# W_out split one chunk earlier, its first projections inside the last chunk, and new orders in the prelude, the router and the expert tables

**Trace summary.** One profiled execution on the slowest core, in us unless ns is written; L12 is line 12 of the kernel. 1 busy time (PEld: TensorE's weight loads), 2 busy tenths in 40 slices (PEclk: granted clock), 3 DMA queues, 4 the chain that ended last, 5 costly groups with the idle time before them and its releaser, 6 DMA issues. The chain is left out here.

```text
span 1966.3 us, 29727 instructions
## 1 busy us (share of the span) xinstructions
PE 1796.3 (91%) x9504; PEld 1454.2 (74%) x9505; DVE 973.5 (50%) x2731; ACT 629.9 (32%) x1129; POOL 277.1 (14%) x414
## 2 busy tenths in 40 slices
PE   5799999999999999999994999966999999999990
PEld 4578888888888888888883788855777777777760
DVE  5646766566666566666566456562222222222224
ACT  5634443334443334443336222211111111111113
POOL 4000000000000000000003100011222222222225
PEclk9799999999999999999996999976999999999995
DMA  8887887777787778887773343336899877787739
GB/s 316 338 290 278 280 285 254 246 261 277 278 287 252 246 260 277 278 292 251 245 249 139 128 165 149 149 140 258 297 321 344 303 236 233 236 272 226 220 85 352
DMA packets 195561, 491.26 MB, mean 250 GB/s; under 512 B 25066, under 2 KB 27444, under 8 KB 183236
## 3 DMA queue, kind: packets, MB, share of 16 engines
q1 hardware_dynamic: 176372, 421.98, 59.8%
q0 software_dynamic: 14400, 51.52, 10.7%
q10 hardware_dynamic: 4752, 17.30, 2.3%
HBM read 416.14 MB, written 74.58 MB: 250 GB/s over the span
## 5 line engine op out<-in xcount | busy, mean ns | idle before, releaser
L725 PE MATMUL bank<-w_in_hi,x_hi 128*128 128x512 f32 x952 | 397.5, 417 | 20.1 <-DVE w_ring L1019 19.3
L730 PE MATMUL bank<-w_ring,x_hi 128*128 128x512 f32 x952 | 381.8, 401 | 2.5 <-DMA w_ring<-w_split_dram 2.5
L1838 PE MATMUL bank<-region 128*128 x1536 | 341.1, 381 | 2.6 <-DMA region<-w_down 2.1
L1838 PEld LDWEIGHTS bank<-region 128*128 128x128 f32 x1536 | 293.3, 191 | 62.3 <-issue 25.2
L727 PE MATMUL bank<-w_in_hi,x_lo 128*128 128x512 f32 x833 | 333.5, 400 | 0.0
L725 PEld LDWEIGHTS bank<-w_in_hi,x_hi 128*128 128x128 f32 x952 | 181.9, 191 | 65.5 <-DVE w_ring L1019 21.8
L730 PEld LDWEIGHTS bank<-w_ring,x_hi 128*128 128x128 f32 x952 | 181.7, 191 | 50.4 <-DMA w_ring<-w_split_dram 6.7
L727 PEld LDWEIGHTS bank<-w_in_hi,x_lo 128*128 128x128 f32 x833 | 159.8, 192 | 31.5
L1965 DVE TENSOR_TENSOR hid<-silu_gate,bank 128x256 f32<-128x256 f32 x48 | 20.2, 421 | 311.0 <-ACT silu_gate L1778 311.0
L1867 PE MATMUL bank<-region,hidT 128*128 x376 | 173.7, 605 | 0.0
L448 POOL TENSOR_TENSOR rs<-ms,mhalf 128x8 f32<-128x8 f32 x17 | 28.0, 1647 | 702.5 <-DVE ms L1236 702.5
(11 more groups left out here) (305 smaller groups left out, 2769.1 us busy)
## 6 DMA issues: line engine op xcount, KB each, us to landing
w_ring<-w_split_dram SPq DMA_DIRECT2D x896, 256.0 KB, 4.3
region<-w_gate SPq DMA_DIRECT2D x32, 1024.0 KB, 5.1
region<-w_up SPq DMA_DIRECT2D x32, 1024.0 KB, 7.3
region<-w_down SPq DMA_DIRECT2D x32, 1024.0 KB, 11.9
w_split_dram<-w_ring SPq DMA_DIRECT2D x28, 512.0 KB, 8.0
yT_dram<-conv_tanh ACTq DMA_DIRECT2D x17, 512.0 KB, 5.1
x_in<-x ACTq DMA_DIRECT2D x16, 512.0 KB, 6.2
yT<-yT_dram SPq DMA_DIRECT2D x16, 512.0 KB, 4.3
```

Of the source, the lines that this page charges most:

```text
L725: nc.tensor.matmul(dst, xhi[:, k, :], hi_w(g, pos, i), start=first, stop=False)
L730: nc.tensor.matmul(dst, xhi[:, k, :], lo_w(g, pos, i), start=False, stop=False).then_inc(ring_used[e % RING_W][i], 1)
L1838: mm = nc.tensor.matmul(bank[2 + p][:, i * D_EXPERT:(i + 1) * D_EXPERT], xT[p][:, k, :], w, start=(k == 0), stop=(k == KT - 1))
```

**Timings so far.**

| what | value |
|---|---|
| median of 3 runs | 1970.16 us (1967.51 to 1971.69) |
| profiled execution, its own time | 1968.16 us |
| its span | 1966.3 us |
| mean granted TensorE clock | 0.959 of full speed |
| TensorE matmul busy | 1796.3 us (91%) |
| VectorE, ScalarE, GpSimd busy | 973.5 us (50%), 629.9 us (32%), 277.1 us (14%) |
| bytes moved | 491.26 MB, mean 250 GB/s |

**Reference program.**

```python
D_MODEL, SEQ, N_META = 1024, 2048, 16
N_EXPERTS, TOP_K, D_EXPERT, EXPERT_BLOCK = 32, 2, 256, 128      # 4 groups of 8

h = concat([meta, x])                                  # 16 + 2048 frames
z = rmsnorm(h, norm1_g) @ w_in                         # 1024 x 3608
y_m = head_rmsnorm(mlstm(silu(conv(q, k)), v, gates)) * sigmoid(o)
y_g = head_rmsnorm(gla(q_g, k_g, v_g, decay)) * silu(gate_g)
h = h + concat([y_m, y_g]) @ w_out                     # 1024 x 1024
xn = rmsnorm(h, norm2_g)
group = argmax(softmax(xn @ wr_g + br_g))
top2 experts of that group, gate = softmax(top2 logits) * p_group
tokens sorted by expert, each expert padded to blocks of 128:
    yb = (silu(xb @ w_gate[e]) * (xb @ w_up[e])) @ w_down[e]
h = h + sum of yb * gate
out = rmsnorm(h, final_norm_g)[16:]
```

**Modification.** It has these parts:

- W_out is loaded and split during the chunk before the last: ScalarE issues the loads in 8 pieces and makes the high parts, VectorE makes the low parts (GpSimd did). Both halves of tile 0 times W_out stand at the head of the last chunk's TensorE work and the first half of tile 1 behind the output of its recurrence. The last chunk leaves out the updates of the states (kgt, kT, kw, cu, su), which nobody reads.
- In every chunk the transposes of the gates stand ahead of those of y, and the transposes of z (t_qkg) ahead of the wait for the third group of levels.
- Prelude: the last weight group is split, and the gate projection p_gg(0) computed, ahead of the gates, the logs and the last convolution tap. The spare rows of zeros are stored from another buffer at the start.
- Router: the wait for the last store of y, and the constants of GpSimd, come later; y tiles are loaded one tile further ahead.
- Experts: at first only experts 0 and 1 are loaded, 2 and 3 after the first gather has landed. The matmul that transposes the table of experts stands behind the 32 that sort the slots. Six small VectorE operations on the two halves of the slots become three.

```diff
-        w_out_loaded = [sem(f"w_out_loaded{g}") for g in range(2)]
+        w_out_loaded = [sem(f"w_out_loaded{k}") for k in range(KT)]
...
+            sp.wait_ge(acc_zeroed, 1)
+            for spare in (t["xn2"][TILES], t["h"][TILES]):
+                sp.dma_start(spare, y).then_inc(zeros_stored, 16)
...
-                sp.wait_ge(gg_ready, CHUNKS)
-                w_out = t["w_out"].rearrange("(k p) n -> p k n", p=P)
-                raw = views["w_raw"].rearrange("p (k n) -> p k n", k=KT)
-                for g in range(2):
-                    ks = slice(g * KT // 2, (g + 1) * KT // 2)
-                    sp.dma_start(raw[:, ks, :], w_out[:, ks, :]).then_inc(w_out_loaded[g], 16)
+                sp.wait_ge(v_ready, CHUNKS)
                 for p in range(2):
-                    sp.dma_start(views[f"yT_{p}"], at(t["yT"], 1 + p)).then_inc(c_all["y_loaded"][p], 16)
                     sp.dma_start(views[f"h_{p}"], at(t["x"], p)).then_inc(c_all["x_loaded"][p], 16)
+                sp.wait_ge(c_all["y_lo_out"], 1)
+                sp.dma_start(views["yT_0"], at(t["yT"], 3)).then_inc(c_all["y_loaded"][0], 16)
 
             chunk_program(sp, mix, before_last)
-            sp.wait_ge(yT_stored, 16 * CHUNKS)
             sp.wait_ge(zeros_stored, 16 * 2)
...
-            def before_last():
-
-                for k in range(KT):
-                    at_k = slice(k * D_MODEL, (k + 1) * D_MODEL)
-                    pool.wait_ge(w_out_hi, k + 1)
-                    pool.tensor_tensor(views["w_lo"][:, at_k], views["w_raw"][:, at_k],
-                                       views["w_hi"][:, at_k].bitcast(F32), ALU.subtract).then_inc(w_out_lo, 1)
-                pool.wait_ge(w_out_lo, KT)
-
-            chunk_program(pool, mix, before_last)
+            chunk_program(pool, mix)
...
             split_hi(G_VG)
             out_v(0, 0)
+            split_hi(G_GG)
             out_misc(0, 0)
-            split_hi(G_GG)
             out_vg(0, 0)
-            logs(0)
             x_high(1, 1)
             x_square(1)
             x_high(1, 0)
             out_gg(0, 0)
+            logs(0)
...
+            def load_w_out(ks):
+
+                w_out = t["w_out"].rearrange("(k p) n -> p k n", p=P)
+                raw = views["w_raw"].rearrange("p (k n) -> p k n", k=KT)
+                act.wait_ge(q_ready, CHUNKS)
+                for k in ks:
+                    act.dma_start(raw[:, k, :], w_out[:, k, :]).then_inc(w_out_loaded[k], 16)
+
+            def split_w_out(ks):
+                for k in ks:
+                    act.wait_ge(o_ready if k < KT // 2 else qkg_ready, CHUNKS)
+                    act.wait_ge(w_out_loaded[k], 16)
+                    at_k = slice(k * D_MODEL, (k + 1) * D_MODEL)
+                    nc.scalar.activation(views["w_hi"][:, at_k], views["w_raw"][:, at_k], ACT.Copy,
+                                         scale=vec[:, R_MG + k:R_MG + k + 1]).then_inc(w_out_hi, 1)
+
+            def load_y():
+
+                act.wait_ge(v_ready, CHUNKS)
+                for p in range(2):
+                    act.dma_start(views[f"yT_{p}"], at(t["yT"], 1 + p)).then_inc(c_all["y_loaded"][p], 16)
+
+            def split_y(p):
+                act.wait_ge(vg_ready, CHUNKS)
+                act.wait_ge(c_all["y_loaded"][p], 16)
+                nc.scalar.activation(views[f"y_hi{p}"], views[f"yT_{p}"], ACT.Copy).then_inc(c_all["y_hi_out"], 1)
...
+                if w_out_now:
+                    load_w_out(range(KT // 2))
...
-                act.wait_ge(kgt_ready, c + 1)
-                nc.scalar.activation(khat, bank[5][:, 0:2 * P], ACT.Copy).then_inc(khat_out, 1)
-                if last:
-
-                    for k in range(KT):
-                        if k % (KT // 2) == 0:
-                            act.wait_ge(w_out_loaded[k // (KT // 2)], 16)
-                        w_k = views["w_raw"][:, k * D_MODEL:(k + 1) * D_MODEL]
-                        link(nc.scalar.activation(w_k, w_k, ACT.Copy, scale=vec[:, R_MG + k:R_MG + k + 1]))
-                        nc.scalar.activation(views["w_hi"][:, k * D_MODEL:(k + 1) * D_MODEL], w_k,
-                                             ACT.Copy).then_inc(w_out_hi, 1)
-                    for p in range(2):
-                        act.wait_ge(c_all["y_loaded"][p], 16)
-                        nc.scalar.activation(views[f"y_hi{p}"], views[f"yT_{p}"], ACT.Copy).then_inc(c_all["y_hi_out"], 1)
-                if not last:
+                if not last:
+                    act.wait_ge(kgt_ready, c + 1)
+                    nc.scalar.activation(khat, bank[5][:, 0:2 * P], ACT.Copy).then_inc(khat_out, 1)
+                    if w_out_now:
+                        load_w_out(range(KT // 2, KT))
+                        split_w_out(range(2))
...
+                    split_w_out(range(2, 5))
...
+                    split_w_out(range(5, KT))
+                    load_y()
...
+            p_gg(0, x_T_between=True)
             pe.wait_ge(small_loaded, 48)
             pe.wait_ge(consts_v, 1)
             pe.wait_ge(masks, 1)
             gates(0, 0)
             decays(0)
-            p_gg(0, x_T_between=True)
...
-                if not last:
                     p_o(c + 1, range(2))
+                else:
+
+                    pe.wait_ge(w_out_lo, KT)
+                    pe.wait_ge(c_all["y_lo_out"], 1)
+                    pe.wait_ge(vg_out, CHUNKS)
+                    w_hi, w_lo = [views[w].rearrange("p (k n) -> p k n", k=KT) for w in ("w_hi", "w_lo")]
+                    project_half(nc, bank[1][:, :], views["y_hi0"], views["y_lo0"], w_hi, w_lo,
+                                 1).then_inc(c_all["o_ready"], 1)
+                    pe.wait_ge(gate_done, CHUNKS)
+                    project_half(nc, bank[0][:, :], views["y_hi0"], views["y_lo0"], w_hi, w_lo,
+                                 0).then_inc(c_all["o1_ready"], 1)
...
-                if level_groups(c):
-                    pe.wait_ge(lvl_done, len(LEVEL_GROUPS) - 1)
-                else:
+                if not level_groups(c):
                     pe.wait_ge(em_in, c + 1)
                     pe.wait_ge(qs_ready, c + 1)
                     p_qkg(c + 1, range(2, 4))
                 if not last:
                     t_qkg(c + 1)
+                if level_groups(c):
+                    pe.wait_ge(lvl_done, len(LEVEL_GROUPS) - 1)
...
+                else:
+                    pe.wait_ge(c_all["y_lo_out"], 2)
+                    project_half(nc, bank[2][:, :], views["y_hi1"], views["y_lo1"], w_hi, w_lo,
                                  0).then_inc(c_all["o1_ready"], 1)
 
+                if not last:
+                    gates(c + 1, nxt)
...
-                if last:
-                    project_half(nc, bank[1][:, :], views["y_hi0"], views["y_lo0"], w_hi, w_lo,
-                                 1).then_inc(c_all["o_ready"], 1)
-                else:
-                    gates(c + 1, nxt)
+                if not last:
                     decays(c + 1)
                     p_gg(c + 1, x_T_between=not (isinstance(c, int) and c + 2 >= CHUNKS))
...
             split_lo(G_VG)
-            convolve(0, 0, range(3, 4))
+            split_lo(G_GG)
             out_misc(0, 0)
             v.wait_ge(masks, 1)
             v.wait_ge(small_loaded, 48)
-            gates(0)
-            split_lo(G_GG)
             x_low(1, 1)
             x_low(1, 0)
+            gates(0)
+            convolve(0, 0, range(3, 4))
             out_gate(0)
...
+            def split_w_out(ks):
+                for k in ks:
+                    at_k = slice(k * D_MODEL, (k + 1) * D_MODEL)
+                    v.wait_ge(w_out_hi, k + 1)
+                    nc.vector.scalar_tensor_tensor(views["w_lo"][:, at_k], views["w_raw"][:, at_k],
+                                                   vec[:, R_MG + k:R_MG + k + 1], views["w_hi"][:, at_k].bitcast(F32),
+                                                   ALU.mult, ALU.subtract).then_inc(w_out_lo, 1)
+
+            def split_y(p):
+                v.wait_ge(c_all["y_hi_out"], p + 1)
+                nc.vector.tensor_tensor(views[f"y_lo{p}"], views[f"yT_{p}"], views[f"y_hi{p}"].bitcast(F32),
+                                        ALU.subtract).then_inc(c_all["y_lo_out"], 1)
...
+                if last:
+                    split_y(1)
...
+                    if w_out_now and g == 1:
+                        split_w_out(range(2))
...
-                if last:
-                    for p in range(2):
-                        v.wait_ge(c_all["y_hi_out"], p + 1)
-                        nc.vector.tensor_tensor(views[f"y_lo{p}"], views[f"yT_{p}"], views[f"y_hi{p}"].bitcast(F32),
-                                                ALU.subtract).then_inc(c_all["y_lo_out"], 1)
...
+                    if w_out_now:
+                        split_w_out(range(5, 7))
                     gates(c + 1)
+                    if w_out_now:
+                        split_w_out(range(7, KT))
```

(164 more changed lines are left out.)

21 lines of the change are left out of this document (11 added, 10 removed).

**Effect.** Faster: a run takes 2.1% less time than it did.

| what | before | after |
|---|---|---|
| median | 1969.06 us (4 runs) | 1927.84 us (4 runs, 1924.33 to 1928.37) |
| ratio of the times | 1 | 0.9787, 95% interval 0.9775 to 0.9798 |
| span of the profiled execution | 1966.3 us | 1925.6 us |
| mean granted TensorE clock | 0.959 | 0.965 |

The kernel became faster by 2.1%, about 41 us. The slices of the page after show the hole of the last chunk filled (the 4 of before is now at least 8), while the dip of the expert tables is still there, in slices 27 and 28.

The account below looks back on a forecast made before the run. TensorE was taken to bound chunks, router and experts, so waits cut there should reach the end. Terms of 22, 11, 8 and 3 us sum to 44 of 1970, shaded to 42: 1928 us, range 1916 to 1944.

Parts of the forecast that it names:

- the terms for the last chunk with the router: Last chunk and router: early split of W_out, moved half tiles and earlier router start, less 3 us charged, net 22 us.
- The split leaves VectorE's chain (13 us): Last chunk: with W_out split a chunk earlier, the waits for y_hi and y_lo shrink, about 13 us go.
- The state updates are worth 1 to 2 us: Last chunk: 1 to 2 us more go with the state updates.
- The half tiles move into idle time: Last chunk: three half-tile projections, 5.70 us each at full clock, move into idle time; one no longer stands behind y.
- One half tile leaves the router (5.7 us), and the wait for the last store of y (4 us): Router: loses one half tile (5.70 us) and no longer waits at its start for y's last store (about 4 us).
- The loop's two waits (11 us): Chunk loop: TensorE's two waits, 7.2 and 5.2 us, are covered by work put ahead of them, 11 us.
- The rival that the forecast named: Every chunk: gate transposes wait for VectorE's misc, 3 us in 16 chunks (48 us), giving 1974 us; slower had 0.03.
- The expert tables (8 us): Experts: slot matmuls start about 3 us earlier, first gather shares bandwidth with half the weights (4 us); with merged operations 8.
- The prelude's order (3 us): Prelude: p_gg starts at once instead of after the gates, but its last weights land as late as before; 3 us.
- Added work in the chunk before the last (a charge of 3 us): Chunk before last: some 10 us of splitting each on ScalarE and VectorE, mostly idle there; 3 us for delays, late loads.

**Why the prediction was right, and which of its steps missed.**

The measured outcome is 1927.84 us against 1969.06, ratio 0.9787. The forecast was 1928 us with a range of 1916 to 1944. So 41.2 us went where the sum said 44 and the forecast, shaded without a reason that it named, 42. Most steps held, but that the total came within 1 us is in part luck: the terms for the last chunk with the router were 2 us too high, 2.7 us were given back behind the expert tables, and the prelude gave 2.9 us more than forecast, for a reason that was not in the forecast.

The main cause: in the last chunk TensorE had nothing to do but the recurrence, and the recurrence stood behind the split of W_out. VectorE waited 9.18 us for the high part of y and then worked 4.85 us on the low part, and TensorE waited 12.32 us for VectorE. With the split one chunk earlier, this wait is gone, and 11 us of projection run in the empty stretch between the last gate projection and the recurrence. The forecast put this part, with the router's start, at 22 us net; its terms as listed (13, 1 to 2, two half tiles of 5.7, 4, less 3) make 26 to 27, and about 22 only when one half tile is counted. The two traces give 19.8 us from the last matmul of the gate projection to the end of the router (278.4 to 258.6 us), and a kernel with this part but with the loop's, the prelude's and the experts' orders of before took 1946.15 us instead of 1970.01, with 18.5 us of the gain in that stretch.

- *The split leaves VectorE's chain (13 us).* Right. The first half tile behind the recurrence started 44.9 us behind the last gate matmul before, 31.1 us after, and 30.9 us in a kernel with the early split and all its half tiles behind the recurrence: 13.8 and 14.1 us, state updates included. The work itself also shrank: before, the two operations on y_lo took 1.57 and 3.35 us while GpSimd subtracted W_out's low parts; after, with GpSimd idle, 1.22 and 1.21 us. The lines of before:

```profile
1072.25 2.36 POOL L463 TENSOR_TENSOR w_lo<-w_raw,w_hi 128x1024 fp32r<-128x1024 f32 x1
1074.58 3.31 POOL L463 TENSOR_TENSOR w_lo<-w_raw,w_hi 128x1024 fp32r<-128x1024 f32 x1
...
1074.12 1.57 DVE L1200 TENSOR_TENSOR y_lo<-yT,y_hi 128x1024 fp32r<-128x1024 f32 x1 [9.18 <-ACT y_hi L667]
...
1075.62 3.35 DVE L1200 TENSOR_TENSOR y_lo<-yT,y_hi 128x1024 fp32r<-128x1024 f32 x1
```

  Each operation on y_lo ended 1.1 us behind the end of the GpSimd operation that ran when it started (1074.61 and 1075.69, 1077.89 and 1078.97 us). The Trainium skill, in "SBUF — State Buffer", section "SBUF: two separate sides", says that a GpSimd operation and a VectorE operation with two inputs from that memory exclude each other on a shared port for the whole instruction. By that rule y_lo waited for GpSimd, and the trace agrees.
- *The state updates are worth 1 to 2 us.* Not shown. Left out of the kernel before, they gave a ratio of 0.9999 (0.9987 to 1.0010), less than 2.6 us. There the split still held the last chunk; without them beside the early split no kernel was compared.
- *The half tiles move into idle time.* Right, and it is about half of this part: with tile 0's two halves placed behind the recurrence again, and the split left early, the kernel took 1937.31 us, 9.5 us more by the medians, and 9.3 us of it show in the last chunk.
- *One half tile leaves the router (5.7 us), and the wait for the last store of y (4 us).* Mis-sized. Between the transposes of y and the router's tile 0 the change gained 3.8 us. A half tile of 5.7 us left that stretch too. But TensorE's waits there stayed (0.48 and 1.89 us before, 2.27 us after), since before, the store was waited for while TensorE computed that half tile: it was issued at 1091.16 us, SyncE's first load for the router followed at 1095.64, and the half tile filled 1089.6 to 1095.3. So the store's 4 us and the half tile overlap and can't both be counted. And the half tile that is left took 7.3 us instead of 5.7, at a clock of 0.77:

```profile
1062.94:1070.36 7.42, 7.34 (x24) 0.77 0.80 189
```

  Between tile 0 and tile 1, where the second half tile left, the change gained 2.8 us, not 5.7, and 0.7 us were lost by the router's end. What took the rest there is the clock (2.1 us: the same work took 10.06 us busy instead of 7.98) and a wait of 0.74 us for the first logits:

```profile
1103.40:1117.10 13.70, 13.68 (x73) 1.00 0.48 182
```

```profile
1070.40:1081.20 10.80, 10.06 (x48) 0.84 0.72 283
```

  These are the stretches from tile 0 to tile 1, before and after (stretch, length, TensorE busy, clock). Before, TensorE had waited no more than 0.48 and 1.89 us since the transposes of y, and was granted 2.4 GHz throughout (1.00). After, it had waited 2.27 us at the router's start and 0.74 us for the first logits, and part of the stretch ran at 1.2 GHz, where a matmul of 512 columns follows the one before in 0.43 us instead of 0.23. The Trainium skill, in "TensorE: Matmul & The Clock Gate", section "Part 1: The HAM clock gate", names these two levels as the only ones; the spacings of 0.43 and 0.23 us in the trace agree.
- *The loop's two waits (11 us).* Right. The kernel before with these two orders alone took 1956.36 us instead of 1970.01, ratio 0.9938 (0.9920 to 0.9955), 12.2 us less. The waits of 7.2 and 5.2 us are gone in both traces. The rival that the forecast named, that the transposes of the gates would wait in every chunk for VectorE to copy out the small projection that they read, did not come: no such wait is left between 150 and 1000 us in the trace of that kernel or of the change.
- *The expert tables (8 us).* Right up to the first block: 8.2 us by the two traces. With all four experts' weights loaded at once again TensorE waited 10.60 us for the first gather instead of 5.94, with the DMA engines fully busy (share 1.01 instead of 0.36), and the kernel took 1931.77 us, 3.9 more. The order of the table's matmuls and the merged operations are the other 3.5 us. What the forecast left out: block 0's gate and up took 10.04 us instead of 8.66, at a clock of 0.71 instead of 0.82 in that stretch, and 1.5 us of the 8.2 were gone by block 1. It varies from trace to trace, though: 9.51 to 10.04 us in the three kernels that load two experts first, 8.66 to 9.63 in the five that load four.
- *The prelude's order (3 us).* Wrong. The forecast let the gate projection start at once and counted what it had waited. With the old order put back in the changed kernel the time is 1927.99 us against 1927.84: no difference clear of the noise. What failed is the overlap. The projection did start sooner, and the transposes behind its first half came 3.1 us earlier in the mean (three traces against two), but TensorE then waited for the first low parts of W_in to come back from memory, and that wait ended at 92.8 us in the new order and 92.7 in the old. The prelude did get 5.9 us shorter in the two traces, but five kernels with the zeros stored at the start reach the first broadcast of rows at 107.4 to 110.4 us in either order, and three with the zeros among the pieces of W_in at 111.1 to 114.4: 3.9 us by the means, and the rest within the spread of single traces. So the term came out larger than forecast by a part of the change to which the forecast gave nothing.
- *Added work in the chunk before the last (a charge of 3 us).* Right in kind, open in size. From the first broadcast of rows to the last gate matmul the traces have 923.7 us before, 922.4 with the early split and the old orders, 910.6 with the new orders alone, and 910.5, 912.1, 913.4 and 914.2 us in the four kernels with both. In these four TensorE waited 0.2, 1.6, 2.5 and 3.5 us for the ring, in the same order, and in the trace of the change 2.3 of the 3.5 us fall in the chunk before the last (0.5 us before). So with the orders the charge is between nothing and 3.6 us, and it goes by the late ring loads that the forecast named.

**What to carry to other kernels.**

Where the matmul engine waits at the seam of two phases, look for the next phase's preparation standing in the recurrence's own program order: moving it a step earlier pays twice, by the wait that it takes from the chain and by the matmul work that can then fill the empty stretch. Check each part alone where two parts act in the same stretch: here a changed place for two stores of zeros did what the new order was credited with. Count what a removed stretch of work does to the clock of what follows, since 2.1 of a removed 5.7 us went there. Where work is brought forward, look for the next load behind it: here 3.1 us were gained and then waited away.

**What the runs showed of the hardware.**

- Two VectorE operations of 128x1024 elements with two inputs took 1.57 and 3.35 us beside GpSimd's operations of 2.36 and 3.31 us, 1.22 and 1.21 us without it.
- One issue on SyncE's queue took 3.40 us for a store of 512 KB repeated from one 128x128 buffer, and the load behind it 3.51 us, against 0.37 us for most loads. The stores from a plain 128x1024 buffer, at the start, took 2.88 and 0.43 us.
- The first gather of 128 rows kept TensorE waiting 10.5 to 11.2 us beside 12 MB of weights, in five kernels, and 5.93 to 6.07 us beside 6 MB, in three. In the wait the DMA engines' busy share was 1.01 (423 GB/s) beside 12 MB, in the two kernels where it was read, and 0.36 (100 GB/s) beside 6 MB, in one.
